# The third use of five weight pieces: read as f32 and cast again, and only then written back as bf16

### What is the reference?

```
def _layer(x, conv_prev, mem_k, mem_v, sgu_fn, ...weights...):
    z = x @ w_in                                    # 1024 -> [u | v | B | C | x_in], 5 x 512
    u, v, gb, gc, xin = split(z)
    a_out = sgu_fn(u, layernorm(v), w_s, b_s)       # position mixing in blocks of 128
    cx = gc * xin
    conv = causal depthwise width-3 convolution of cx
    mix = concat([a_out, gb * conv]) @ w_out
    x = layernorm(ALPHA * x + mix)
    q = x @ w_q                                     # cross-attention, 256 memory tokens, 4 heads
    p = softmax(q mem_k^T / 16)
    x = layernorm(ALPHA * x + (p mem_v) @ w_mem_o)
    f = (silu(x @ w_gate) * (x @ w_up)) @ w_down    # D_FF = 2816
    x = layernorm(ALPHA * x + f)
    ...
def reference(...):
    mk, mv = mem_prompt @ w_mem_k, mem_prompt @ w_mem_v
    hp = _layer(x_prompt, zeros, mk, mv, ...)
    hs = _layer(x_sample, state_conv, cache_mem_k, cache_mem_v, ...)
```

### Which lines change?

Five pieces (in_c1, in_c2, in_c3, out0, out1) cast three times and are written back in the third use. In the second period their five write-backs go; in the third period their five loads are casts from f32 on GpSimd's queue, where they were loads of bf16 on SyncE's, and the five write-backs stand there. From the fourth period on everything is as it was.

```
-CASTS = {"out0": 2, "out1": 2}
-CASTS.update({"in_c%d" % m: 2 for m in range(1, 4)})
+CASTS = {"out0": 3, "out1": 3}
+CASTS.update({"in_c%d" % m: 3 for m in range(1, 4)})
 CASTS.update({"gu%d" % j: 2 for j in range(11)})
 CASTS.update({n: 3 for n in DN})
```

### What did one profiled run look like?

One profiled execution on the slowest core, in us unless ns is written; L12 is line 12 of the kernel. 1 busy time (PEld: TensorE's weight loads), 2 busy tenths in 40 slices (PEclk: granted clock), 3 DMA queues, 4 the chain that ended last, 5 costly groups with the idle time before them and its releaser, 6 DMA issues.

```text
span 3306.2 us, 48732 instructions; the slowest of 8 cores (3281.1 to 3306.2 us)
## 1 busy us (share of the span) xinstructions
PE 3199.3 (97%) x16642; PEld 1516.0 (46%) x16642; DVE 2080.8 (63%) x3637; ACT 876.4 (27%) x1687; POOL 457.9 (14%) x498
## 2 busy tenths in 40 slices
PE   7889999999999999999999999999999999999898
PEld 3444444444444444444444444444444444444454
DVE  4554654755657466766767676775767667576554
ACT  1422312222122222313222231222323122231320
POOL 2111111412404010100101010000101001010000
PEclk9899999999999999999999999999999999999999
DMA  9999899799947645656465565547456766855452
GB/s 178 213 188 198 191 247 193 223 224 238 268 149 211 215 163 182 221 211 199 178 221 195 193 212 211 197 172 230 186 205 215 216 212 193 235 182 195 148 178 99
DMA packets 108128, 659.93 MB, mean 200 GB/s; under 512 B 13040, under 2 KB 18032, under 8 KB 40880
## 3 DMA queue, kind: packets, MB, share of 16 engines
q1 hardware_dynamic: 88464, 555.53, 48.6%
q0 software_dynamic: 18000, 97.27, 17.7%
q10 hardware_dynamic: 1424, 4.02, 0.5%
HBM read 672.61 MB, written 81.28 MB: 228 GB/s over the span
## 4 chain that ended last, share of the span: by engine, by line
PE 82%; DMA 10%; DVE 3%; issue 2%; POOL 1%; ACT 1%; SPq 0%; DVEq 0%; POOLq 0%; ACTq 0%
PE bank L1244 32%; PE bank L1117 12%; PE bank L1165 11%; PE bank L1286 8%; PE bank L1265 7%; PE bank L1208 5%; PE bank L1099 3%; DMA ringB<-wpk 3%; DMA ringA<-wsc 2%; PE bank L1177 1%; DMA ringB<-wsc 1%; DMA wsc<-ringB 1%; DMA ringB<-ssc 1%; DMA ringA<-wpk 1%; PE bank L1189 1%
## 5 line engine op out<-in xcount | busy, mean ns | idle before, releaser
L1244 PE MATMUL bank<-feat,ringB 128*128 128x512 bf16 x5632 | 1250.1, 379 | 7.9 <-DVE st L1528 2.2
L1244 PEld LDWEIGHTS bank<-feat,ringB 128*128 128x128 bf16 x5632 | 550.3, 98 | 669.2 <-issue 19.5
L1570 DVE TENSOR_TENSOR hT<-bank,scr 128x512 bf16<-128x512 f32 x352 | 238.6, 690 | 488.6 <-PE bank L1244 253.8
L1165 PE MATMUL bank<-ringA,F 128*128 128x512 bf16 x1984 | 454.3, 382 | 20.2 <-DMA ringA<-wpk 11.1
L1117 PE MATMUL bank<-feat,ringA 128*128 128x512 bf16 x1984 | 454.4, 381 | 5.7 <-DMA ringA<-wsc 5.6
L1894 POOL TENSOR_TENSOR rs<-ve,mhalf 128x1 f32<-128x1 f32 (+1 forms) x130 | 185.3, 1425 | 1621.8 <-DVE ve L1532 1621.8
L1739 ACT ACTIVATE row<-xbuf 128x1024 bf16<-128x1024 f32 x128 | 135.3, 1057 | 1019.5 <-DVE xbuf L1541 1019.5
L1165 PEld LDWEIGHTS bank<-ringA,F 128*128 128x128 bf16 x1984 | 193.6, 98 | 251.4 <-issue 29.1
L1117 PEld LDWEIGHTS bank<-feat,ringA 128*128 128x128 bf16 x1984 | 192.0, 98 | 227.7 <-issue 10.1
L1772 ACT ACTIVATE scr<-bank 128x512 f32<-128x512 f32 x352 | 201.5, 595 | 317.5 <-PE bank L1244 317.3
L1265 PE MATMUL bank<-ringB,hT 128*128 128x512 bf16 x1112 | 255.1, 380 | 4.6 <-DMA ringB<-wpk 4.6
(11 more groups left out here) (164 smaller groups left out, 2815.4 us busy)
## 6 DMA issues: line engine op xcount, KB each, us to landing
ringB<-wsc SPq DMA_DIRECT2D x167, 1024.0 KB, 7.2
ringA<-wsc SPq DMA_DIRECT2D x105, 1024.0 KB, 7.6
ringB<-ssc SPq DMA_DIRECT2D x81, 1024.0 KB, 6.0
ringA<-fsc SPq DMA_DIRECT2D x62, 1024.0 KB, 13.0
ringB<-wpk POOLq DMA_DIRECT2D x36, 1024.0 KB, 15.2
y_prompt<-xbuf SPq DMA_DIRECT2D x64, 512.0 KB, 3.0
xbuf<-x_prompt SPq DMA_DIRECT2D x60, 512.0 KB, 10.0
ringA<-wpk POOLq DMA_DIRECT2D x18, 1024.0 KB, 21.7
```

Of the source, the lines that this page charges most:

```text
L1165: i = e.matmul(b[:, :], lhsT=left4, rhs=w[:, kc * 512:(kc + 1) * 512], start=n == 0, stop=n == 7)
L1244: i = e.matmul(b[:, a:512], lhsT=w[:, o:o + 128], rhs=FF[:, kc, a:512], start=kc == 0, stop=kc == 7)
L1570: e.tensor_tensor(out=hT[:, f, :], in0=bank(("gu", t, f, 1)), in1=sg[:, 0:512], op=ALU.mult).then_inc(sem["h"], 1)
```

### How long did it take before?

| | |
|---|---|
| time, median of 3 runs | 3309.71 us (3306.23 to 3473.36) |
| profiled execution | 3307.96 us, span of its slowest core 3306.2 us |
| PE busy | 3199.3 us, 97% of the span |
| DVE, ACT, POOL busy | 63%, 27%, 14% |
| DMA traffic | 659.93 MB, mean 200 GB/s |
| hardware DMA queue q1 | 555.53 MB, 48.6% of 16 engines |
| software DMA queue q0 (the casts) | 97.27 MB, 17.7% of 16 engines |

### What was predicted before the run?

TensorE was taken to set the time over the whole span, but the DMA engines to limit the second and third periods. 3309.7 - 8 (second) + 19 (third) gave about 3321 us; predicted 3320 us, range 3301 to 3337 us.

### Did it help?

The kernel now needs 0.55% more time.

The changed kernel is slower: 3328.01 us (median of 6 runs, lowest 3323.75). Against the kernel before on the same chip the ratio is 1.0055, 95% interval 1.0041 to 1.007, or about 18 us more.

A forecast was written before the change was run, and what follows sets the result against it.

The forecast's parts named there:

- The second period: Second period: five write-backs go, three (9 us) ahead of out0's cast, for which TensorE waits 9.5 us; 8 us saved.
- The added engine time: Third period: five write-backs (15 us) and five casts replacing plain loads (5 x 3.6 = 18 us) add 33 us.
- The room: Third period's start: DMA share 0.74 in 400 to 420 us; some 10 of the 33 us hidden there.
- the overlap in that sum: Third period: of 33 us, some 10 hidden in room and 3 or 4 in overlapping waits; about 19 us remain.
- 3 or 4 in waits that overlap: Third period: 3 or 4 of the 33 us added DMA time hidden in TensorE waits that overlap.
- the load of out0: Third period by 460 us: DMA full, TensorE already waits 4.6 us; the load becomes a cast behind three more casts.
- From the fourth period on nothing changes: Fourth period to the end of the kernel: no change in time, nothing added to the sum.
- The sum: Whole kernel: 3309.7 - 8 + 19 = about 3321 us, slower by 0.3%; predicted 3320 us.
- prefetch would hide nearly all of the third period's traffic: With idle DMA around 380 to 440 us: third loses 4 us at most, second gains 12, about 3302 us; no separate chance.
- GpSimd's order would expose all 33 us: Third period: casts queued behind each other on GpSimd could show all 33 us, about 3335 us; no separate chance.

The follow-up runs named there:

- the casts alone: Against the kernel before, five third-period loads became casts from f32, write-backs staying in the second period and none added to the third: ratio 1.0038 (1.0022 to 1.0055).
- full write-backs alone: Kernel before with the five pieces written back again in the third period, no cast added, second period's write-backs kept: 3330.34 and 3331.87 us.

### Why was the prediction right in direction and too small in size?

**Main cause.** The time grew because the third period (tile 2 of 16, about 384 to 597 us) already had its DMA engines nearly full and got 33 us more of DMA engine time, of which 24 to 26 us lengthened it. On core 3 the two main DMA queues were busy for 186.4 of 214 us before and for 219.7 of 238 us after. TensorE is busy for the same 202.0 and 201.3 us there, so what was added is idle time. On the mean of the 8 cores 21.8 us of the 25.6 are idle time, and 3.9 us are added to its busy time, in matmuls that ran slower: the mean granted clock of the period fell from 0.98 to 0.94. That it is the traffic is shown by two runs in which the order of the queues was that of the added work and the bytes were not: the five loads issued by GpSimd but read as bf16 gave a ratio of 1.0007 (0.9991 to 1.0024), and the five write-backs at their place in SyncE's queue but of 32 KB each gave 1.0003 (0.9989 to 1.0017). With the casts alone the kernel took 1.0038 times the time before, and with full write-backs alone the third period took 230.2 us against 214.3 us with the small ones. Not shown is that order would cost nothing in a period that has the traffic as well, nor how much of a full write-back's cost is that it holds its slot in the ring until it has landed.

**The second period.** The prediction was that five write-backs less, three of them ahead of out0's cast, would save 8 us. Measured 10.4 us (end of the period at 383.9 us before, 373.5 us after, mean of the cores). TensorE's wait for that cast, 9.5 us on the slowest core, is gone, and with it the slice in which its granted clock was 0.76 of 2.4 GHz. On the mean of the cores 7.6 us of the gain are idle time, near the 8 us foreseen, and 2.8 us are matmuls at a higher clock, which the 8 us left out. With the second period's write-backs kept and all else changed, the period ended at 386.1 us on another chip, so they are what held it.

**The added engine time.** Predicted 15 us for five write-backs and 18 us for five casts in place of plain loads, from 2.9 us per MB on the hardware queue and 6.3 us per MB on the casting queue; 33 us. Measured 33.3 us on core 3, 33.0 us on the mean of the cores. Taken apart it is less even. On core 3 the casts alone added 17.6 us of queue time over the run with small write-backs, write-backs alone 19.9 us, or 4.0 us for each, where the forecast had the 3.0 us of an average piece. Apart they add up to 37.5 us there, on the mean of the cores to 34.8 us (16.8 and 18.0); together, in the change, the sum was the predicted one, so the size of either alone is known to a few us only.

**The room.** Predicted that some 10 us would vanish in engine time that was idle near the period's start. On core 3 the share at 380 to 440 us went from 0.89 to 1.02, which is 7.8 us, and at 440 to 560 us from 0.99 to 1.00, about 1 us. In all the idle time fell by 9.3 us on core 3 (27.6 to 18.3 us) and by 7.3 us on the mean of the cores. That room is not free of charge. With in_c1 to in_c3 alone moved, whose casts and write-backs fall into or near it, the third period was 15.7 us longer for 19.5 us of added queue time, and TensorE's wait for the next piece, a plain load, was 16.0 us.

**The step that failed** is the overlap in that sum: of the 33 us, 10 were to be hidden in the room and "3 or 4 in waits that overlap", so that 19 us would remain. Hidden were 7.3 us in all (9.3 us on core 3), and the period was 25.6 us longer (212.7 to 238.3 us, mean of the cores; 24 us on core 3). The 3 or 4 us had no row behind them, and from 440 to 560 us, where TensorE's waits lie, the added work found about 1 us of idle engine time. A wait that TensorE has before did not absorb new traffic: the engines were busy during it (share 0.99 to 1.02), so new traffic stood in line behind it. The prediction also looked for the loss at the load of out0. That wait grew from 4.0 to 14.0 us on core 3, but the same backlog came out again as 6.9 us behind the residual add, whose input rows waited for the store of old results (SyncE's wait for such stores 9.0 us before, 30.5 us after), and as 11.9 us for gate/up casts, 4.5 us before.

**A second step that failed** is "From the fourth period on nothing changes", a term put at nothing. After TensorE's last matmul GpSimd's closing DRAIN took 11.5 us where it took 7.6, on every core, and it ends last. These 3.9 us have no part in the third period's traffic: the five loads issued by GpSimd as bf16 left that period as it was (213.2 us) and have the longer DRAIN, with a mean span 3.7 us over that of the kernel before, and full write-backs alone have the short one. Why a few more DMAs on GpSimd's queue lengthen it stays open.

**The sum.** Predicted -8 + 19 = 11 us and 3320 us; measured -10.4 + 25.6 = 15.2 us at the end of the third period, 18.8 us in the mean span, ratio 1.0055 and 3328.01 us. From the forecast's 11 to 18.8 us, the third period accounts for +6.6 us, the second for -2.4 us and the DRAIN for +3.9 us. Between the third period and the last matmul the kernel stays 15 to 17 us behind, with code that did not change.

**The rivals.** That prefetch would hide nearly all of the third period's traffic did not happen: it hid 7 to 9 us. That GpSimd's order would expose all 33 us did not either, and order alone lengthened the third period by nothing. The Trainium skill, "DMA: Bandwidth & Descriptors", section "Issuing engines are not separate DMA queues", says that DMAs started by different engines run on the same 16 DMA engines and interleave, and that issuing from several engines saves issue time only; the third period with its five loads moved from SyncE to GpSimd, 213.2 us for 212.7, agrees.

### What carries over to other kernels?

In a stretch where the DMA engines are full, count what a move brings and takes in engine time per queue, and subtract only idle engine time that lies where the added work falls: of the 28 us idle in this period some 9 were of use, most of them before its waits began. Waits that were already there were no cushion here, as the engines were busy in them. Deferring a write-back by one use costs one more f32 read as well, and pays only if the later stretch is emptier than the earlier one; here it went from a stretch where it cost 10 us to one where, with its casts, it cost 26. To tell traffic from order, keep the order and shrink the bytes. And look behind the last matmul too: 3.9 of the 18.8 us arose there, far from the code that changed.

### What did the runs show of the hardware?

- A casting DMA of 1.05 MB (bf16 at its destination, f32 at its source) took 6.6 us of all 16 engines' time, over twice the 3.0 us of the average such piece on the hardware queue; put in place of plain loads, five of them added 17.6 us on core 3. It is the cast and not the queue: over the kernel before, GpSimd's queue gained 12.7 us in the third period with 4.5 MB of plain bf16 loads (2.8 us per MB) and 34.8 us with 5.2 MB of casts (6.7 us per MB), core 3.
- A write-back of 1.05 MB from SBUF to DRAM took about 4 us of the 16 engines' time: 19.9 us for five on core 3, 18.0 us on the mean of the cores, both over the run with small write-backs. The average of that queue is 3.0 us. One profile each.
- In a full stretch what SyncE issued became late, and what GpSimd cast for ring B hardly did. From 385 to 570 us on core 3, medians before and after: the 512 KB stores of y_prompt took 10.9 and 30.6 us to land, the 1 MB write-backs of ring B 13.8 and 27.5 us, the 512 KB loads of x_prompt 14.9 and 29.4 us, but the 1 MB casts for ring B only 13.9 and 15.8 us.
- GpSimd's DRAIN at the end of the program took 7.6 us in the kernels in which it issued 171 DMAs and 11.5 us in those with 174 or 176, on all 8 cores of all eight kernels, and the span ended with it.
